# Prefix tiles of a hybrid decoder layer: x prepared further ahead, one weight unit moved to VectorE, two gates reordered

### What is the reference?

```python
def reference(x, c, ...):
    mod = (silu(c) @ ada_w + ada_b)
    sh1, sc1, g1, sh2, sc2, g2 = split(mod, 6)
    h = rmsnorm(x, norm1_g) * (1 + sc1) + sh1
    x = x + g1 * hybrid_mixer(h, ...)      # below
    h = rmsnorm(x, norm2_g) * (1 + sc2) + sh2
    x = x + g2 * conv_gated_ffn(h, ...)
    return rmsnorm(x, final_g)

def hybrid_mixer(h, ...):
    z, xbc, dt_raw, gm = split(h @ w_in)
    xs, bm, cm = split(silu(causal_dwconv(xbc)))          # 4 taps
    dt = softplus(dt_raw + dt_bias)
    y = ssd_chunked(xs, dt, -exp(a_log), bm, cm) + d_skip * xs   # a scan over the sequence
    y = rmsnorm(y * silu(z), ssd_norm_g)
    u, v = split(gelu(gm)); v = rmsnorm(v, v_norm_g)
    sv = tril(ws) @ v + bs                                # within chunks of 128 tokens
    g_out = rmsnorm(u * sv, gm_out_g)
    return concat([y, g_out]) @ w_out
```

### What was edited?

In the prefix, squares, their sum and the rsqrt steps of a tile are moved to earlier places, by up to a tile; GpSimd makes the sum of the following tile between norm and split; the upper parts of the second tile are made in three groups instead of four. In the first tile unit 3's lower part is made by VectorE in quarters, unit 2's and 3's quarters come one or more output tiles earlier, and the exponential for dt comes before the first SiLU. Waits of `stat`, `decay` and `dt_product` follow. Behind the own tile, gates 4 and 5 of u come ahead of seven of the eight lower parts of y.

```diff
-QUARTERED = (0, 1, 2, 4)
+QUARTERED = (0, 1, 2, 3, 4)
...
+STAT_AT = (7, 6, 2)
+RSTD_AT = ((25, 26), (21, 22), (9, 12))
...
             mask_first_h()
             reduce(1)
-            low_w(3)
+            reduce(2)
             for r in range(1, R + 1):
                 norm_h(r)
-                if r > 1:
-                    split_h(r)
-                if r < R:
+                if 2 <= r < R:
                     reduce(r + 1)
-                if r == 1:
-                    split_h(r)
+                split_h(r)
...
             for q in range(NCONV):
                 r, i = (q // PER, q % PER) if q < Q_OWN else (R, q - Q_OWN)
+                if (r, i) == (2, 0):
+                    squares_x(4)
                 tap(q)
                 if q == 1:
                     high_w(2)
+                    dt_exp_of(0)
                 if q:
                     silu(q - 1)
                 if i == 0 and r:
                     dt_copy(r)
+                    if r == 1:
+                        squares_x(3)
                     dt_exp_of(r)
                 if r < R:
                     if q == 1:
-                        dt_exp_of(0)
-                    if q == 2:
                         high_w(3)
+                    if q == 3:
+                        squares_x(2)
                     if q == 4:
-                        squares_x(2)
                         high_w(4)
-                    if i == 6 and 0 < r < R - 1:
-                        squares_x(r + 2)
-                    at = i - (5 if r == 0 else 2)
-                    if 0 <= at < 4:
-                        high_h(r + 1, (2 * at, 2 * at + 1))
                     if i == DECAY_AT[r]:
                         act.wait_ge(dec_mm, r + 1)
                         A.activation(sdec[:], b_sum[:, 3:5, :], ACT.Exp).then_inc(dec_exp, 1)
+                    if i == 7 and 2 <= r <= R - 3:
+                        squares_x(r + 3)
+                    if r == 0 and 5 <= i < 8:
+                        high_h(1, ((0, 1, 2), (3, 4, 5), (6, 7))[i - 5])
+                    elif r and 1 <= i < 5:
+                        high_h(r + 1, (2 * i - 2, 2 * i - 1))
...
-                if r < R - 1 and at >= 28:
-                    for n in range(2 * (at - 28), 2 * (at - 27)):
-                        x_rstd(r + 2, n)
-                if 1 <= r <= R - 1 and at < 3:
-                    for n in range(4 + 2 * at, min(6 + 2 * at, RSTD_STEPS)):
-                        x_rstd(r + 1, n)
+                if r <= R - 2:
+                    first, rest = RSTD_AT[min(r, 2)]
+                    if at == first:
+                        x_rstd(r + 2, 0)
+                    if rest <= at < rest + 4:
+                        x_rstd(r + 2, 2 * (at - rest) + 1)
+                        x_rstd(r + 2, 2 * (at - rest) + 2)
...
                 conv(q)
-                if q in (1, 2):
-                    low_w(2, 2 * q - 2)
-                    low_w(2, 2 * q - 1)
-                if q in (5, 6):
-                    low_w(4, 2 * q - 10)
-                    low_w(4, 2 * q - 9)
                 if r < R and i == 5:
                     weight_tokens(r)
+                if q in (0, 1, 2, 3, 5, 6):
+                    m, quarter = {0: (2, 0), 1: (2, 2), 2: (3, 0), 3: (3, 2), 5: (4, 0), 6: (4, 2)}[q]
+                    low_w(m, quarter)
+                    low_w(m, quarter + 1)
...
             gate_u(2)
             gate_u(3)
-            for k in range(KD):
-                low_y(k)
+            low_y(0)
             gate_u(4)
             gate_u(5)
+            for k in range(1, KD):
+                low_y(k)
             gate_u(6)
             gate_u(7)
...
-                    if q in (2, 4, 8):
+                    if q in (2, 4, 6, 8):
                         pe.wait_ge(wq_lo, 4 * QUARTERED.index(q // 2) + k // 2 + 1)
...
-                if r == R:
-                    pe.wait_ge(dec_exp, R)
+                if r >= 1:
+                    pe.wait_ge(dec_exp, r)
+                if r == MOD_TILE + 1:
+                    pe.wait_ge(mod_ok, 2)
...
-                if r == MOD_TILE + 2:
-                    pe.wait_ge(mod_ok, 2)
-                elif r == 1:
+                if r == 1:
                     pe.wait_ge(stat_read, 1)
-                elif r >= 2:
+                elif r <= 3:
                     pe.wait_ge(dec_exp, r - 1)
+                else:
+                    pe.wait_ge(dt_abs, r - 1)
...
                 pe.wait_ge(da_ok, r + 1)
+                if 2 <= r <= R - 2:
+                    pe.wait_ge(stat_read, r + 3)
...
-                    if i == 9 and r < R - 1:
+                    if r < R - 1 and i == STAT_AT[min(r, 2)]:
                         stat(r + 2)
```

### Where does the old version spend its time?

How to read it: one execution, slowest core, us unless ns; L and a number is a source line. 1 busy time by engine, 2 the same in 40 slices (tenths; PEclk the granted TensorE clock), 3 DMA queues, 4 the chain that set the end, 5 groups by cost and what they waited for, 6 DMA issues and landing times.

```text
span 793.1 us, 16270 instructions; the slowest of 8 cores (785.2 to 793.1 us)
## 1 busy us (share of the span) xinstructions
PE 728.4 (92%) x5449; PEld 673.0 (85%) x5449; DVE 556.5 (70%) x1137; ACT 402.2 (51%) x623; POOL 231.2 (29%) x221
## 2 busy tenths in 40 slices
PE   3896799999999999999999999979999999999992
PEld 1456689998889989899979888969999899999992
DVE  2556876879786588887656865887887876655533
ACT  2237638483757465555473634444455655545430
POOL 0023644454544345425133765730000000000000
PEclk9898889999999999999999999989999999999997
DMA  8953131604030413124131145424634564536503
GB/s 221 337 196 108 54 90 72 209 7 161 1 109 1 161 54 107 55 108 159 55 107 54 54 159 131 190 107 159 213 107 160 206 219 160 179 115 184 180 36 53
DMA packets 23168, 99.98 MB, mean 126 GB/s; under 512 B 1968, under 2 KB 11440, under 8 KB 13744
## 3 DMA queue, kind: packets, MB, share of 16 engines
q1 hardware_dynamic: 23088, 98.95, 37.7%
HBM read 97.89 MB, written 1.06 MB: 125 GB/s over the span
## 4 chain that ended last, share of the span: by engine, by line
PE 68%; DVE 15%; issue 8%; ACT 4%; POOL 2%; DMA 1%; DVEq 1%; ACTq 0%; SPq 0%; POOLq 0%
PE banks L1492 49%; PE bank L1492 3%; PE banks L1655 2%; DVE acc L1041 2%; PE banks L1629 2%; DVE adasum L1019 2%; PE banks L1581 2%; POOL x_sq L476 1%; DMA ada_raw<-ada_first 1%; PE bank L1543 1%; DVE w_lo L1027 1%; PE banks L1690 1%; DVE z_sb L1387 1%; PE banks L1713 1%; DVE y_lo L1244 1%
## 5 line engine op out<-in xcount | busy, mean ns | idle before, releaser
L1492 PE MATMUL banks<-h_hi,wx_hi 128*128 128x260 f32 (+1 forms) x640 | 195.6, 306 | 7.9 <-DVE wx_lo L1027 6.4
L1492 PE MATMUL banks<-h_hi,wx_lo 128*128 128x260 f32 (+1 forms) x640 | 184.8, 289 | 0.0
L1492 PE MATMUL banks<-h_lo,wx_hi 128*128 128x260 f32 (+1 forms) x640 | 184.6, 288 | 0.0
L1041 DVE SCALAR_TENSOR_TENSOR acc<-banks,vecs_sb,acc 128x256 f32<-128x256 f32 (+1 forms) x246 | 117.6, 478 | 61.1 <-ACT acc L625 50.3
L1492 PE MATMUL banks<-h_hi,w_hi 128*128 128x258 f32 (+1 forms) x512 | 150.0, 293 | 2.8 <-DVE acc L1461 1.9
L1492 PE MATMUL banks<-h_hi,w_lo 128*128 128x258 f32 (+1 forms) x512 | 145.5, 284 | 0.0
L1492 PE MATMUL banks<-h_lo,w_hi 128*128 128x258 f32 (+1 forms) x512 | 145.5, 284 | 0.0
L1492 PEld LDWEIGHTS banks<-h_hi,wx_hi 128*128 128x128 f32 x640 | 124.1, 194 | 11.9 <-issue 11.3
L1492 PEld LDWEIGHTS banks<-h_lo,wx_hi 128*128 128x128 f32 x640 | 124.5, 195 | 2.3 <-issue 2.2
L1492 PEld LDWEIGHTS banks<-h_hi,wx_lo 128*128 128x128 f32 x640 | 124.2, 194 | 0.0
L561 ACT ACTIVATE w_hi<-raw 128x2048 fp32r<-128x2048 f32 (+1 forms) x59 | 104.0, 1763 | 36.1 <-PE banks L1492 25.7
(11 more groups left out here) (318 smaller groups left out, 1509.7 us busy)
## 6 DMA issues: line engine op xcount, KB each, us to landing
raw<-units SPq DMA_DIRECT2D x64, 1024.0 KB, 5.1
raw<-units SPq DMA_DIRECT2D x16, 704.0 KB, 4.1
ada_raw<-ada_first SPq DMA_DIRECT2D x8, 1024.0 KB, 20.0
x_raw<-x_pre SPq DMA_DIRECT2D x7, 1040.0 KB, 9.8
x_raw<-x_own SPq DMA_DIRECT2D x1, 1048.0 KB, 7.8
x<-x_own SPq DMA_DIRECT2D x1, 1032.0 KB, 12.7
out<-x SPq DMA_DIRECT2D x4, 258.0 KB, 6.0
wsT<-ws_t SPq DMA_DIRECT2D x1, 512.0 KB, 4.7
```

Source lines behind the costliest of these rows:

```text
L1041: ins = V.scalar_tensor_tensor(out=a[:, 0:t], in0=bank[q % 3][:, lo:lo + t], scalar=vec("cw", 12 * (2 - back) + j), in1=a[:, 0:t], op0=ALU ...
L1492: ins = T.matmul(out, w, a, start=first and n == 0, stop=last and n == 2)
```

### How fast was the old version?

| | |
|---|---|
| time, median of 3 runs | 798.15 us (797.9 to 799.53) |
| time of the profiled execution | 794.49 us |
| its span on the slowest core | 793.1 us |
| busy: TensorE matmul, VectorE, ScalarE, GpSimd | 728.4, 556.5, 402.2, 231.2 us |
| 62 to 110 us (first tile): TensorE busy, granted clock | 35.08 of 48.0 us, 0.85 |
| 150 to 190 us (third tile): TensorE, VectorE busy, clock | 38.72, 33.08 of 40.0 us, 1.00 |
| 190 to 232 us (fourth tile): TensorE, VectorE busy, clock | 39.69, 34.93 of 42.0 us, 1.00 |
| 314 to 356 us (seventh tile): TensorE, VectorE busy, clock | 40.03, 35.21 of 42.0 us, 0.96 |
| copy of one prefix tile of x: issue to landing | 9.8 us (median of 7) |

### What happened to the run time?

Change in run time: -0.95%.

| | before | changed |
|---|---|---|
| time, median of 4 runs each | 798.46 us (797.9 to 799.53) | 791.59 us (788.9 to 791.87) |
| ratio | | 0.9905, 95% interval 0.9881 to 0.9929 |
| span of the profiled execution, slowest core | 793.1 us | 790.5 us |
| busy on core 4: TensorE, VectorE, ScalarE, GpSimd | 728.4, 556.5, 402.2, 231.2 us | 734.2, 560.6, 399.2, 220.7 us |

The change makes the kernel faster by 6.9 us; 16.7 us was forecast. In the profiled execution of the changed kernel TensorE's granted clock is 0.81 for 39 to 61 us on each core from about 540 us on, which the profiled execution of before does not have; the clock of before's timed runs is not on record. In later executions, the mean clock of whose cores shows no such loss, before took 791.7 to 795.7 us and the changed kernel 784.7 to 787.8 us.

What follows compares the result with a forecast made beforehand. TensorE was taken to bound the stages changed. First tile 13 to 14 us, later tiles 3.5 and gates 2.5 net sum to 19 to 20, less 3 held back: 781.5 us, between 774 and 791.

Steps and rivals of the forecast that it cites:

- The direction: Whole kernel: faster with chance 0.93, the same 0.03, slower 0.04.
- the two gates: Two u gates ahead of seven lower parts: remove a 4.5 us wait of the spatial products, 2.5 us net.
- the first tile's: First prefix tile: nearly all of TensorE's wait goes, with lower clock, less the next tile's norm: 13 to 14 us.
- the 12.8 us of waits added up: First tile: TensorE's waits for weights' lower parts (6.4 us), VectorE taking a transposed tile (4.9) and the next split (1.5).
- The 3 us of lower clock: First tile: about 3 us of lower clock behind TensorE's waits, to be won along with them.
- the 3.50 us that two quarters took on VectorE: First tile: two quarters beside GpSimd's 5.88 us unit-3 subtraction took 3.50 us; the two just before took 1.3.
- The later tiles: Prefix tiles after the first: sums a tile further ahead take away TensorE's wait for them, counted as 3.5 us.
- The wait of 4.3 us for the sums of squares: Later prefix tiles: TensorE waits 4.3 us for sums of squares; making them a tile further ahead takes this away.
- what would be given back: First output product, paced by the lower parts at about 0.9 us each, leaving 2.5 us net of a 4.5 us wait.
- The way to be slower: About 803 us if ScalarE stands at earlier squares, TensorE starving 3 to 4 us in six tiles, and paced output costs the gates' gain.

### Why was the prediction wrong in size, and where it was right?

**The direction was right, and mostly for another reason.** A gain with a chance of 0.93 was forecast, and the kernel is faster, 791.59 against 798.46 us, ratio 0.9905. The size was not right: 16.7 us were forecast and 6.9 measured, 7 to 8 in executions whose clock did not fall to 0.81 (about 785 us against 791.7 on the same chip and 793.3 on another). The prefix, which was to bring all but 2.5 us, brought next to nothing: with the gates put back and all of the prefix as changed, the kernel took 792.48 us beside 793.31 (ratio 0.9986, interval 0.9971 to 1.0). That the sign held is owed to the two gates, which were forecast at 2.5 us and gave 6.0.

**The main cause: VectorE, not TensorE's waits, bounds the first tile.** The step that failed is the first tile's: the prediction took TensorE for what bounds it, and added up TensorE's waits there and the lower clock behind them, to win 13 to 14 us. The first tile went from 47.4 to 42.4 us, so 5 us were won (5.5 by the median of the eight cores). All but 1.5 us of the 12.8 us of waits added up ended in VectorE's queue, and VectorE is busy 38.8 us in that tile, against TensorE's 34.6. A gain of 13.5 us would have left a tile of 33.9 us, shorter than VectorE's own work. The change adds unit 3's subtraction to that work and takes some contention away, and VectorE is busy 39.0 of 42.4 us behind it. What was won is VectorE's idle time, 8.6 us before and 3.4 with the change, above all its wait of 2.8 us for the exponential of dt, which ScalarE now makes earlier. TensorE's waits became one wait of 6.5 us for VectorE's copy of a transposed tile, which comes in order behind the quarters of unit 3. That the work of VectorE sets the length is shown by a run with GpSimd's sums cut to 8 columns: on core 4 VectorE's busy time fell by 2.7 us, TensorE's wait for the copy by 2.8 and the tile by 2.7; on the eight cores VectorE's time fell by 1.8 to 2.8 us and the tile by 2.2 to 2.8. The 3 us of lower clock did not come either: what the granted clock took from the tile is 5.75 us before and 5.7 with the change, by the medians of the eight cores.

**The contention was read, and then forgotten.** The prediction named the 3.50 us that two quarters took on VectorE beside GpSimd's subtraction, where the pair before it took 1.3, and counted it as removed. With the second sum ahead of the norm, GpSimd adds squares for 4.74 us in the same place, and the operations beside it take 1.12, 1.12 and 1.10 us, where they take 0.22, 0.25 and 0.30 without it. The Trainium skill, "SBUF — State Buffer", section "Who interferes with whom", says that a VectorE instruction with two SBUF inputs contends with a GpSimd instruction that reads SBUF, that `tensor_scalar` can contend too, in a mode that takes both ports, and that in such a mode whoever issues first gets the shared pair for the whole instruction. The traces agree: the first of the three has two SBUF inputs, the other two are `tensor_scalar`, and all three stretch to about the length of one GpSimd addition (4.74 us for four, 1.19 each), while conv taps, which read a PSUM bank and one SBUF tile, stay at 0.48 us.

**The later tiles: a gain of 3.5 us was forecast, and they lost 3 to 5.** The wait of 4.3 us for the sums of squares did go, as forecast. In its place TensorE waits for the decay's input six times instead of twice (4.7 us instead of 2.5) and for weighted copies (4.3 us). With x from the fourth tile on prepared where it was before, and all else as changed, the second to seventh tiles took 245.2 to 245.6 us on the five cores whose clock stayed full through them, against 248.8 to 249.1 on such cores with the change and 245.3 and 245.6 before: so x further ahead costs 3.5 us, all that these tiles lose at full clock. What core 4 loses in the second to sixth tiles, 5.1 us, holds 1.7 us of lower clock (a granted clock of 0.96 in the third tile). The whole kernel without it took 782.4 and 782.9 us, about 2 us less than the fastest of the change. That VectorE is the link is shown in part: it is busy 199.8 us there instead of 193.5 for the same operations, since GpSimd's norm now lies beside the short additions and weights that follow the decay, where an addition takes 1.05 instead of 0.18 us, and its sums beside others; with the sums cut to 8 columns VectorE was busy 196.7 us, and the six tiles took 1.8 us less. Of 3.8 us between two such cores 1.85 are TensorE standing idle (9.8 us against 8.0), and 1.95 lie inside what counts as busy and stay open. How much of it ScalarE's earlier upper parts cost was not tried by itself.

**The gates: 2.5 us were forecast and 6.0 won.** With this alone, before went from 793.31 to 787.28 us (ratio 0.9923, 0.9907 to 0.9939). The mechanism was as forecast: the wait of 4.5 us of the spatial products went. The term that was mis-sized is what would be given back. The seven lower parts of y took 4.93 us, 0.70 each and not 0.9, and TensorE waited 0.3 us for them; and the lower clock behind the wait (0.50 from 527 to 534 us, gone with the gates alone), at which the last spatial products took 3.21 us instead of 1.86, went with it and had not been counted. The timeline of TensorE with the gates alone, the last spatial products and the first of the output projection:

```profile
523.30 1.65 PE L1755 MATMUL banks<-wsT,vtok 128*128 128x128 f32 x10
524.88 0.39 PE L1493 MATMUL banks<-y_hi,w_hi 128*128 128x258 f32 x1
...
526.13 0.36 PE L1493 MATMUL banks<-y_hi,w_hi 128*128 128x258 f32 x1 [0.27 <-DVE y_lo L1244]
```

The output projection starts at 524.9 us instead of 530.4, with the spatial products 0.5 us later than before: 22.9 us between the two instead of 28.9.

**The way to be slower did not come about.** It was that ScalarE stands at the earlier squares until the copy of x has landed, 3 to 4 us in each of six tiles. It stood so twice in the first profile of the changed kernel, for 2.7 and 1.0 us, and not at all in the second.

The sum by stages, before against the changed kernel in an execution without 0.81: on core 4 first tile 5.0 us won, six tiles 3.4 lost, own tile 0.4 won, gates 6.0 won, rest 0.2 won: 8.2 us. By the medians of the eight cores it is 5.5 won, 3.8 lost, 0.6 won, 6.1 won and 1.8 lost, 6.7 us; the last term is no work of the change, as two executions of before differ by as much there (246.4 and 248.2 us).

### What carries over to other kernels?

Before the waits of the busiest engine are added up as a gain, compare the stage that would be left with the busy time of the engine that ends the waits: where most of them end in one queue, that engine's work is the floor, here 39 us under a stage from which 13.5 of 47 were to be won. Work that is moved off an engine's neighbour, or earlier, must be placed against what then runs beside it: x prepared further ahead took away waits of 4.3 us and still made the six tiles 3.5 us longer, with short VectorE operations beside GpSimd four to six times as long. A wait ahead of a dense stretch can be worth more than its length, since the lower clock behind it goes too: here 6.0 us for a wait of 4.5. And stages are compared at like clocks, over all cores: on one core a tile that differed by 3.5 us differed by 0.5 at full clock.

### What did the runs show of the hardware?

The granted clock of TensorE showed a third level beside 1.2 and 2.4 GHz: 0.81 of full clock, in stretches of 8 to 20 us, mostly between stretches at 1.00, with TensorE busy without a break at either. In the one profiled execution that had it, the stretches were alike on cores 0 to 3 (on core 0 540 to 555, 560 to 576 and 624 to 639 us), on 4 and 5, and on 6 and 7, 39 to 61 us in all on each core, and the last stage on core 4 took 253.4 instead of 247.5 us. The Trainium skill, "TensorE: Matmul & The Clock Gate", Part 1, tells of a peak-current limiter that takes a die to 13/16 of the clock when several of its cores run dense matmuls. The level agrees; but the same program ran through the same stage on all eight cores without a stretch at 0.81 in another execution, at a mean clock of 0.99 to 1.00, so here dense matmuls on all cores did not suffice for it.
